# A hybrid attention step on eight cores: a new order for the own stage's loads, and its last six adaLN units as products of high and low parts

### Which function is being tuned?

```python
def block(x, cond, rope, ctx_kv, s_f0, s_b0, ...):
    sh1, sc1, g1, sh2, sc2, g2 = jnp.split(jax.nn.silu(cond) @ ada_w + ada_b, 6, axis=-1)
    h = modulate(rms_norm(x, n1), sh1, sc1)
    # h @ w_in -> gated linear attention (4 heads, two directions) and
    # softmax attention (8 query heads, 2 key heads) over latent keys + 256 cached rows
    out, k, v, s_f, s_b = mixer(h, rope, ctx_kv, s_f0, s_b0, w_in, w_gk2, b_gk2, gla_g, q_g, k_g, w_out)
    x = x + g1[:, None, :] * out
    h = modulate(rms_norm(x, n2), sh2, sc2)
    x = x + g2[:, None, :] * ((silu(h @ w1) * (h @ w3)) @ w2)
    return x, k, v, s_f, s_b
```

### What was edited?

It does five things. In the own stage, the loads of ada units 9 and 10 are issued behind three constants and ahead of the others, and these three get a semaphore of their own, for which the first sums wait in place of all the constants. Ada units 18 to 23 are taken apart: ScalarE copies a unit rounded into `w_hi` or `w_lo`, VectorE (odd units) or Pool (even ones) forms the difference into a low buffer, and TensorE multiplies both parts with the four columns of `c_parts`. The loads of the first two output weight units move from the end of the own stage to the end of attention's loads. The cache rows' loads move from SyncE's queue to ScalarE's. In the shared stage two groups of the tail move to later places in the final products.

```diff
+def prepared(order):
+    out = []
+    for job in order:
+        out.append(job)
+        if job[0] == "ada":
+            out += [("high", n) for n in (job[1] + 2,) if SPLIT_FROM <= n < N_ADA]
+    return out
...
+def half_part(g, n):
+    return (g.w_hi, g.w_lo)[n % 2][:, 1, :]
...
+def half_high(act, g, n):
+    u = ("ada", n)
+    unit_arrived(act, g, u)
+    act.wait_ge(g.s.ada_done, n - 1)
+    act.activation(half_part(g, n), staged(g, u), ACT.Copy).then_inc(g.s.late_hi, 1)
+
+def half_low(eng, g, n):
+    u = ("ada", n)
+    eng.wait_ge(g.s.late_hi, n - SPLIT_FROM + 1)
+    eng.tensor_tensor(half_left(g, n), staged(g, u), half_part(g, n).bitcast(F32), ALU.subtract).then_inc(g.s.late_lo[n % 2], 1)
...
                 last.then_inc(s.ke_total, 1)
                 tail_own(3)
-                tail_own(4)
...
                     if k == 1:
+                        tail_own(4)
+                    if k == 4:
                         pe.wait_ge(s.k_out, NT)
                         tail_own(5)
...
                 load_unit(sp, g, AT[FIRST_OWN] + STAGES)
-                load(ind[:, :], g.c_ind)
-                load(first[0:DK], g.state_f.rearrange("h k v -> k h v"))
-                load(first[DK:P], g.state_b.rearrange("h k v -> k h v"))
-                load(mask[:, :, :, :], g.c_bits)
+                for dst, src in ((ind[:, :], g.c_ind), (first[0:DK], g.state_f...), (first[DK:P], g.state_b...)):
+                    sp.dma_start(dst, src).then_inc(s.own_first, 16)
+                for n in (STAGES + 1, STAGES + 2):
+                    load_unit(sp, g, AT[FIRST_OWN] + n)
                 load(ctx_sum[:, :, :, :], g.c_ctx_sum)
                 load(ctx_mask[:, :, :], g.c_ctx_mask)
+                load(mask[:, :, :, :], g.c_bits)
...
-                for n in range(STAGES + 1, len(OWN_UNITS) + STAGES):
+                for n in range(STAGES + 3, len(OWN_UNITS)):
                     load_unit(sp, g, AT[FIRST_OWN] + n)
...
-                    pe.wait_ge(s.own_const, 16 * 10)
+                    pe.wait_ge(s.own_first, 16 * 3)
...
+                    if halved(n):
+                        pe.wait_ge(s.late_lo[n % 2], (n - SPLIT_FROM) // 2 + 1)
                     for k in range(KC):
-                        last = pe.matmul(row_bank(n), g.cond_silu[:, k, :], staged(g, ("ada", n))[:, k * UNIT:(k + 1) * UNIT], start=k == 0, stop=k == KC - 1)
+                        cols = slice(k * UNIT, (k + 1) * UNIT)
+                        if halved(n):
+                            pe.matmul(row_bank(n), g.c_parts[:, k, :], half_part(g, n)[:, cols], start=k == 0, stop=False)
+                            last = pe.matmul(row_bank(n), g.c_parts[:, k, :], half_left(g, n)[:, cols], start=False, stop=k == KC - 1)
+                        else:
+                            last = pe.matmul(row_bank(n), g.cond_silu[:, k, :], staged(g, ("ada", n))[:, cols], start=k == 0, stop=k == KC - 1)
...
-                for n in range(2):
-                    sp.dma_start(flat(ckr[:, n]), g.cache_k[n * P:(n + 1) * P, :]).then_inc(s.cache_in, 16)
-                    sp.dma_start(flat(cvr[:, n]), g.cache_v[n * P:(n + 1) * P, :]).then_inc(s.cache_in, 16)
...
+                for n in range(STAGES):
+                    load_unit(sp, g, AT[("out", 0)] + n)
...
+                for n in range(2):
+                    act.dma_start(flat(ckr[:, n]), g.cache_k[n * P:(n + 1) * P, :]).then_inc(s.cache_in, 16)
+                    act.dma_start(flat(cvr[:, n]), g.cache_v[n * P:(n + 1) * P, :]).then_inc(s.cache_in, 16)
```

More of the change, by code:

```diff
@@ L51 @@
 STAGES = 2
+SPLIT_FROM = 18
 KEYS = N_LAT + 2 + N_CTX
@@ L113, in own_order @@
     return full
-OWN_ORDER = own_order()
+def prepared(order):
[5 more added lines that the diff above has]
+    return out
+OWN_ORDER = prepared(own_order())
 OWN_GROUPS = {job[1:]: n for n, job in enumerate(job for job in OWN_ORDER if job[0] == "own")}
@@ L168, in place, with halved, half_left @@
     return SLOTS[n], sum(slot == SLOTS[n] for slot in SLOTS[0:n + 1])
+def halved(n):
+    return n >= SPLIT_FROM
+def half_part(g, n):
+    return (g.w_hi, g.w_lo)[n % 2][:, 1, :]
+def half_left(g, n):
+    at, _ = place(AT[("ada", n)])
+    return g.extra_low[:, :] if at == STAGES else g.stage_low[:, at, :]
+def half_high(act, g, n):
[7 more added lines that the diff above has]
+    eng.tensor_tensor(half_left(g, n), staged(g, u), half_part(g, n).bitcast(F32), ALU.subtract).then_inc(g.s.late_lo[n % 2], 1)
 def load_unit(sp, g, n):
@@ L1147, in own_rows @@
         p_own = bank[0][:, 0:UNIT]
-        p_row, p_mod = bank[1][0:2, 0:UNIT], bank[1][:, UNIT:UNIT + 4 * (N_ADA - ADA_FIRST)]
+        p_mod = bank[1][:, UNIT:UNIT + 4 * (N_ADA - ADA_FIRST)]
         p_sums = bank[2]
         after_sums = {job[1] for i, job in enumerate(OWN_ORDER) if job[0] == "ada" and i > OWN_ORDER.index(("ctxa", 3))}
-        row_bank = lambda n: bank[2][0:2, 0:UNIT] if n % 2 and n in after_sums else p_row
-        ada_row = sb("ada_row", [2, 2, UNIT])
+        parts_of = lambda n: 4 if halved(n) else 2
+        row_bank = lambda n: (bank[2] if n % 2 and n in after_sums else bank[1])[0:parts_of(n), 0:UNIT]
+        ada_row = sb("ada_row", [4, 2, UNIT])
         tri = sb("tri", [P, 6, P])
         ind = sb("ind", [P, 2])
+        g.extra_low, = overlaid(nc, [("b_extra_low", [P, KC * UNIT], F32R)])
         g.extra_stage = sb("extra_stage", [P, KC * UNIT])
@@ L1202, in _ @@
                 load_unit(sp, g, AT[FIRST_OWN] + STAGES)
-                load(ind[:, :], g.c_ind)
-                load(first[0:DK], g.state_f.rearrange("h k v -> k h v"))
-                load(first[DK:P], g.state_b.rearrange("h k v -> k h v"))
-                load(mask[:, :, :, :], g.c_bits)
+                for dst, src in ((ind[:, :], g.c_ind), (first[0:DK], g.state_f.rearrange("h k v -> k h v")), (first[DK:P], g.state_b.rearrange("h k v -> k h v"))):
+                    sp.dma_start(dst, src).then_inc(s.own_first, 16)
+                for n in (STAGES + 1, STAGES + 2):
+                    load_unit(sp, g, AT[FIRST_OWN] + n)
                 load(ctx_sum[:, :, :, :], g.c_ctx_sum)
                 load(ctx_mask[:, :, :], g.c_ctx_mask)
+                load(mask[:, :, :, :], g.c_bits)
                 for m, t in enumerate((0, 1, N_LAT)):
@@ L1288, in mixed, with high @@
                     act.activation(g.mixT[:, 0:GH, r0:r0 + rows], bank[5][:, :].rearrange("p (h q) -> p h q", h=GH)[:, :, 0:rows], ACT.Copy).then_inc(s.mixT, 1)
+                def high(n):
+                    half_high(act, g, n)
                 def row(n):
@@ L1292, in row @@
                     need(act, s.ada_fold, n - 1)
-                    act.activation(ada_row[:, n % 2, :], row_bank(n), ACT.Copy).then_inc(s.ada_out, 1)
+                    act.activation(ada_row[0:parts_of(n), n % 2, :], row_bank(n), ACT.Copy).then_inc(s.ada_out, 1)
                 def q(kv, m):
@@ L1300, in q @@
                     act.activation(qsq[:, :, :], qrow[:, j % 2], ACT.Square).then_inc(s.qsq, 1)
-                run({"split": split, "inc": inc, "own": own, "turn": turn, "add": add, "scan": scan, "ctxa": ctx, "ctxb": ctx_sums, "out": out, "mix": mixed, "q": q, "row": row, "silu": silu})
+                run({"split": split, "inc": inc, "own": own, "turn": turn, "add": add, "scan": scan, "ctxa": ctx, "ctxb": ctx_sums, "out": out, "mix": mixed, "q": q, "row": row, "silu": silu, "high": high})
             @block.vector
@@ L1324, in pairs @@
                     kind = int(m == N_OWN)
-                    dve.wait_ge(s.own_const, 16 * 10)
+                    dve.wait_ge(s.own_const, 16 * 7)
                     for r, (src, to, got, done) in enumerate(((p_inc, af, s.af, s.afm), (p_exc, ab, s.ab, s.abm))):
@@ L1334, in scan @@
                     dve.wait_ge(s.first_decay, 1)
+                    dve.wait_ge(s.own_first, 16 * 3)
                     dve.wait_ge(s.u_out, N_OWN)
@@ L1405, in q, with high @@
                     dve.tensor_tensor(to[:, :, 1, :], rot[:, :, :], to[:, :, 0, :].bitcast(F32), ALU.subtract).then_inc(s.q_low, 1)
-                run({"split": split, "turn": turn, "pairs": pairs, "states": scan, "ctxa": ctx, "ctxb": ctx_sums, "out": out, "q": q})
+                def high(n):
+                    if n % 2:
+                        half_low(dve, g, n)
+                run({"split": split, "high": high, "turn": turn, "pairs": pairs, "states": scan, "ctxa": ctx, "ctxb": ctx_sums, "out": out, "q": q})
                 dve.wait_ge(s.ada_fold, N_ADA)
@@ L1414, in _ @@
             def _(pool):
-                pool.wait_ge(s.own_const, 16 * 10)
+                pool.wait_ge(s.own_const, 16 * 7)
                 def turn(m):
@@ L1443, in q, with high @@
                     pool.tensor_tensor(qrs[:, :], qms[:, :], g.neg_half[:, 0:G4], ALU.pow).then_inc(s.qrs, 1)
-                run({"turn": turn, "silu": silu, "out": out, "q": q})
+                def high(n):
+                    if n % 2 == 0:
```

(14 more changed lines are left out.)

### What does the profiler show before the change?

How to read it: one execution, slowest core, us unless ns; L and a number is a source line. 1 busy time by engine, 2 the same in 40 slices (tenths; PEclk the granted TensorE clock), 3 DMA queues, 4 the chain that set the end, 5 groups by cost and what they waited for, 6 DMA issues and landing times. The chain is left out here.

```text
span 960.7 us, 15517 instructions; the slowest of 8 cores (939.3 to 960.7 us)
## 1 busy us (share of the span) xinstructions
PE 818.4 (85%) x5052; PEld 706.2 (74%) x5052; DVE 483.6 (50%) x821; ACT 404.9 (42%) x673; POOL 227.0 (24%) x211
## 2 busy tenths in 40 slices
PE   1739999999998788799996599995779999998995
PEld 0538888888887686467753377773778999998995
DVE  2663357776766574136531556643435444543443
ACT  2674565345333345123112167784426443433331
POOL 2033345434431100103320058884000000000000
PEclk9959998888889887799999689998787999999997
DMA  8981377555454424422445900000522544543441
GB/s 241 335 257 55 98 176 214 156 155 177 111 115 108 101 94 139 174 88 90 142 136 180 335 12 1 1 1 0 167 102 88 171 156 161 173 149 107 165 151 50
DMA packets 44749, 128.07 MB, mean 133 GB/s; under 512 B 6176, under 2 KB 27264, under 8 KB 36096
## 3 DMA queue, kind: packets, MB, share of 16 engines
q1 hardware_dynamic: 43088, 126.58, 42.3%
q10 hardware_dynamic: 1264, 0.40, 0.2%
q0 software_dynamic: 320, 0.10, 0.1%
HBM read 117.11 MB, written 9.96 MB: 132 GB/s over the span
## 5 line engine op out<-in xcount | busy, mean ns | idle before, releaser
L226 DVE TENSOR_TENSOR w_lo<-stage,w_hi 128x2048 fp32r<-128x2048 f32 (+1 forms) x43 | 87.7, 2044 | 70.8 <-ACT w_hi L220 70.8
L220 ACT ACTIVATE w_hi<-stage 128x2048 fp32r<-128x2048 f32 (+1 forms) x43 | 73.7, 1719 | 109.4 <-PE f_p L82 106.0
L80 PE MATMUL f_p<-f_h_hi,w_hi 128*128 128x288 f32 x352 | 105.8, 301 | 3.8 <-DVE f_h_lo L2035 3.4
L81 PE MATMUL f_p<-f_h_lo,w_hi 128*128 128x288 f32 x352 | 105.5, 300 | 0.0
L82 PE MATMUL f_p<-f_h_hi,w_lo 128*128 128x288 f32 x352 | 105.3, 299 | 0.0
L1693 POOL TENSOR_TENSOR t_tlo<-t_prob,t_thi 128x1024 fp32r<-128x1024 f32 (+1 forms) x38 | 87.4, 2317 | 69.1 <-ACT t_thi L1729 69.1
L80 PEld LDWEIGHTS f_p<-f_h_hi,w_hi 128*128 128x128 f32 x352 | 67.5, 192 | 5.8 <-issue 5.8
L2067 POOL TENSOR_TENSOR f_rs<-f_ms,neg_half 128x1 f32<-128x1 f32 (+1 forms) x6 | 3.2, 550 | 286.7 <-DVE f_ms L2012 286.7
L81 PEld LDWEIGHTS f_p<-f_h_lo,w_hi 128*128 128x128 f32 x352 | 67.8, 193 | 0.0
L82 PEld LDWEIGHTS f_p<-f_h_hi,w_lo 128*128 128x128 f32 x352 | 67.7, 192 | 0.0
L80 PE MATMUL f_p<-f_gated_hi,w_hi 128*128 128x288 f32 x176 | 53.0, 301 | 4.6 <-DVE w_lo L226 4.6
(11 more groups left out here) (386 smaller groups left out, 2301.5 us busy)
## 6 DMA issues: line engine op xcount, KB each, us to landing
stage<-up_units SPq DMA_DIRECT2D x22, 1024.0 KB, 5.8
stage<-ada_units SPq DMA_DIRECT2D x14, 1024.0 KB, 5.2
stage<-down_units SPq DMA_DIRECT2D x16, 704.0 KB, 4.6
a_xs<-x_rows SPq DMA_DIRECT2D x18, 512.0 KB, 4.6
a_x<-x_tiles SPq DMA_DIRECT2D x18, 512.0 KB, 5.0
a_xm<-x_rows SPq DMA_DIRECT2D x14, 512.0 KB, 5.7
first_units<-ada_units SPq DMA_DIRECT2D x6, 1024.0 KB, 23.0
keys_d<-a_kst SPq DMA_DIRECT2D x18, 256.0 KB, 3.9
```

Of the source, the lines that this page charges most:

```text
L80: pe.matmul(out, ah, bh, start=first, stop=False, skip_group_check=skip)
L81: pe.matmul(out, ah, bl, start=False, stop=False, skip_group_check=skip)
L220: act.activation(ring_at(g, u, g.w_hi), staged(g, u), ACT.Copy).then_inc(g.s.w_hi, 1)
L226: dve.tensor_tensor(ring_at(g, u, g.w_lo), staged(g, u), ring_at(g, u, g.w_hi).bitcast(F32), ALU.subtract).then_inc(g.s.w_lo, 1)
```

### How long did it take before?

| what | value |
|---|---|
| time, median of 2 runs | 956.03 us (950.8 and 961.26) |
| profiled execution | 962.93 us, its slowest core's span 960.7 us |
| spans of the cores, granted TensorE clock | 939.3 to 960.7 us, 0.892 to 0.930 |
| TensorE matmul busy | 818.4 us, 85% |
| VectorE, ScalarE, Pool busy | 483.6, 404.9, 227.0 us |
| first ada product of the own stage starts | 370.56 us |
| load of ada unit 9 issued | 379.95 us |
| last ada unit's matmuls start | 514.83 us |
| output weight units' loads issued, median to landing | 518.52 us, 8.2 us |
| attention's first key load and cache row load issued | 521.40 and 522.26 us |
| cache rows' loads, median to landing | 10.3 us |
| first matmul of attention on keys | 537.97 us |

### Faster or slower?

Slower: a run takes 1.6% more time than it did.

The changed kernel takes 975.73 us (median of 11 runs, 973.33 to 989.83) against 963.49 us (median of 10) for the kernel before: the ratio is 1.0161, 95% interval 1.0115 to 1.0208. It is slower by 1.6%; the interval just reaches 2%.

A forecast was written before the change was run, and what follows sets the result against it. The prediction took TensorE to bound the own stage, except where a load is late. Its terms, 7.5 + 3.5 + 6.5 - 1.5 = 16 us, with a median before that mixes 950.8 and 961.26, led to 936 us, range 926 to 948.

The forecast's parts named there:

- TensorE bounds the own stage: Own stage, where cores exchange nothing more: TensorE sets the time, except where a load is late.
- The split units would gain 3.5 us: Ada units 18 to 23, own stage: as 16 single products each, about 2.0 us in place of 3.62; 3.5 us survives.
- the lead of the first units: Late ada units of the own stage: what survives of 10 us at most once copies and differences are counted, 3.5 us.
- the sum for a pair of units: Late ada units: copy, Pool's difference and product, 1.7 + 4.6 + 2.0 = 8.3 us, against some 8.2 us before.
- Ada unit 9 earlier, 7.5 us: Own stage: load ahead of the large constants, about 4 us sooner, takes back 7.5 of TensorE's 9.02 us wait.
- Cache rows on another queue, 6.5 us: Attention's start: rows on ScalarE's queue, two output weight units moved last; 6.5 us gained of VectorE's 11.30 us wait.
- Tail group moved, 1.5 us lost: Shared stage: tail group 4 no longer fills the gap before the first final product, 1.5 us lost.
- The time of 936 us: Whole kernel: likeliest time, as the median before mixes 950.8 and 961.26 us; 0.58 for faster by over 2%.
- The strongest way to no gain: Slower Pool differences, TensorE at half clock, six units costing 10 us more, cache rows still crawling: about 953 us; no chance given.
- within 2%: Whole kernel: outcome within 2% of the time before, chance 0.39; slower by over 2% had 0.03.

### Why was the prediction wrong?

The forecast was 16 us faster, 936 us; measured were 975.73 us against 963.49, 12.2 us slower by the medians and 1.6% by the ratio (1.0115 to 1.0208). The main cause is the split of the last six adaLN units into high and low parts. With these units alone put back to plain products the kernel took 963.29 us, and the time that a core needs from the start of its own stage to the end was 589.3 us, against 599.5 us in the changed kernel and 589.8 us in the kernel before (means of eight cores). Words used below: a unit's row of sums is copied by ScalarE and then folded by TensorE into the modulation; the mix is the gated output of the linear attention, which TensorE transposes.

- **TensorE bounds the own stage: true for the last units before, no longer after the change.** From 470 us to the end of the stage TensorE waited for data once before, for 1.5 us; afterwards it waited 6.6 us ahead of the mix and 9.3 us in three folds.
- **The split units would gain 3.5 us: wrong in sign; they cost 10.5 us.** The 3.5 us, "the lead of the first units", had no working behind it. The single costs were near: sixteen products 0.12 us apart at full clock, 1.9 us for a copy (1.7 assumed), 2.3 us for VectorE's difference (2.04), 4.5 us for Pool's (4.6). The step that failed is the sum for a pair of units: the copy, Pool's difference and the product, 1.7 + 4.6 + 2.0 = 8.3 us, against some 8.2 us before. It followed only the buffer of the high part. The pair took 11.6 us. Two things were missing. First, the difference lies in the unit's own staging buffer, and that buffer takes its next load only when the product is done; the load (5.0 us) and its copy (1.9 us) follow, and the row of the unit before stands behind that copy in ScalarE's order (0.4 us, then 1.0 us for the fold). Second, the first product of a pair took 3.4 us and not 2.0, since TensorE had idled ahead of it: the granted clock was 0.62 to 0.84 of full speed in these stretches, between the levels of 1.2 and 2.4 GHz, and 1.00 in the same pairs before. With the row put ahead of the copy the stretch of these units fell only from 32.0 to 29.5 us, since Pool's difference was then what TensorE waited for; with VectorE doing all differences as well it was 28.7, still above the 26.9 us of plain units.
- **No term for what stands behind the new work in its queues.** Unit 18's copy held ScalarE for 1.9 us and its difference held Pool for 4.55 us ahead of a power that the queries need, and the mix comes behind the queries. The stretch up to the last transposes of the mix grew from 54.9 to 60.3 us. With units 18 and 19 left plain it was 54.8 us; with the differences moved from Pool to VectorE it was 57.6.
- **Ada unit 9 earlier, 7.5 us: mis-sized; the stretch gained 1.4 us.** The wait for the unit did fall, from 9.02 to 1.82 us on the slowest cores, and the mean over the eight cores was 7.5 us before. But what was put behind the unit's load is awaited as well: Pool began its first product, with the constants landed, 25.0 us after the stage's start in place of 17.7, and TensorE waited 3.61 us for that and ScalarE 7.76 us. The prediction saw this wait and allowed 1.5 us for it. Its idle time being halved, from 8.4 to 4.2 us in the whole stretch, TensorE still won little, as its busy time rose from 58.7 to 61.5 us. With the late units plain and the loads as changed, seven cores were granted 0.83 to 0.86 of full clock over this stretch and took 65.6 to 66.9 us; the eighth was granted 0.92 and took 59.7 us, the gain that was forecast. No run took the clock and the order of the loads apart.
- **Cache rows on another queue, 6.5 us: nothing came.** The stretch from the last fold to attention's first key product went from 17.4 to 18.0 us. The failed step is that a second queue, with the output units' loads moved away, would carry the rows past the key loads. The last of the four small loads took 13.8 us on the slowest core, with 1.1 MB of keys and then the next keys and 3.4 MB of values on the way. Between 535 and 545 us ScalarE's queue moved 557 packets and SyncE's 591, but 0.26 MB against 2.81 MB. With the rows issued first on SyncE's queue, ahead of the keys, the stretch took 10.9 us. The trace agrees with the Trainium skill, "DMA: Bandwidth & Descriptors", section "Queues, rings and completion order", by which SyncE and ScalarE each own one ring on each of the same 16 engines, and an engine goes round the rings that have work, packet by packet.
- **Tail group moved, 1.5 us lost: no such loss is seen.** It lies ahead of the own stage. The cores that enter the stage early do so at 351.9 us in the kernel before (mean of four), 352.1 us in the changed one (four) and 352.5 us with the late units plain (eight), which is within the scatter of the cores; no run tried the tail alone.
- **The time of 936 us.** 16 us less than 956.03 us, the median that the forecast had, is 940 us; 936 us leans towards the lower of two executions, 950.8 us. More executions of the kernel before gave a median of 963.49 us.
- **The strongest way to no gain** named Pool's slower differences, half clock and crawling cache rows. Pool's differences beside VectorE were no slower than assumed (4.50 us); it was VectorE's small operations that were held. The other two came. It priced the late units at 10 us, which is what they cost, but its 953 us was too low by its own terms: 936 us and the lost 3.5, 10 and 6.5 us make 956 us. It missed that the loads' new order would bring next to nothing. A kernel slower by under 2% was part of the 0.39 for "within 2%"; slower by more had 0.03.

### What carries over to other kernels?

Before a matmul is replaced by cheaper products of prepared parts, follow every buffer of a unit once around, load, copy, difference, product, and the next load behind it, and read what stands behind the new operations in each engine's order. A unit that was used straight from its staging buffer and is now prepared in place holds that buffer longer by the whole preparation; here a plain product took TensorE 3.6 us, and copy and difference together took 4.2 us with VectorE and 6.4 us with Pool. A small load that something waits for belongs ahead of the large ones: issued first it was usable 4.2 us after the first issue here, and on another queue beside the large ones only after 12.3 to 12.5 us.

### What did the runs show of the hardware?

Small operations of VectorE waited for Pool's difference. A `TENSOR_SCALAR` of four elements a row, 0.17 us elsewhere, took 3.46 us from 485.02 us and ended with Pool's difference (483.90 to 488.45); a cast took 4.54 us in place of 0.29 and ended at 522.23, just behind Pool's (517.58 to 522.08). It goes the other way too: two products of Pool, 1.40 us elsewhere, took 3.47 us from 510.56 while VectorE's difference ran until 513.43. These rows are of the changed kernel:

```profile
517.69 4.54 DVE L1449 CAST q_parts<-qs 128x256 fp32r<-128x256 f32 x1
...
510.56 3.47 POOL L1490 TENSOR_TENSOR qs<-gain,b_rope 128x256 f32<-128x256 f32 x2
```

The trace agrees with the Trainium skill, "SBUF — State Buffer", section "SBUF: two separate sides", by which VectorE (in a two-port mode, or with two inputs in SBUF) and GpSimd, which is Pool here, share one pair of ports as an exclusive lock that the first holds for its whole instruction. The difference on VectorE has two such inputs; in which mode the two small operations ran, the trace doesn't tell. With no difference on Pool the wait before the mix fell by 2.9 us, from 6.6 to 3.7 us (means of the cores); that bears the cost out only in part, since Pool's order was freed by the same edit.

Two queues with loads on the way shared the DMA engines by packets and not by bytes: in 10 us SyncE's moved 591 packets with 2.81 MB and ScalarE's 557 packets with 0.26 MB.
